# Mixing loop rewoven, gate bias added on VectorE, dense experts' U and V chunks streamed in pairs

**Profiler page.** How to read it: one execution, slowest core, us unless ns; L and a number is a source line. 1 busy time by engine, 2 the same in 40 slices (tenths; PEclk the granted TensorE clock), 3 DMA queues, 4 the chain that set the end, 5 groups by cost and what they waited for, 6 DMA issues and landing times.

```text
span 3157.8 us, 24718 instructions
## 1 busy us (share of the span) xinstructions
PE 2905.1 (92%) x7592; PEld 1368.9 (43%) x7592; DVE 2249.0 (71%) x4394; ACT 545.5 (17%) x1465; POOL 1354.2 (43%) x1083
## 2 busy tenths in 40 slices
PE   6886989889899897999999999989999999999997
PEld 4553544444444443444444444434444444434443
DVE  0001134978879658898888888878878878878888
ACT  2222222221221221111111111111111111211112
POOL 1010002677777765034454444534544434444543
PEclk9887999898998999999999999999999999999998
DMA  7778658576675677579999999999999999999997
GB/s 287 297 259 298 201 177 282 163 217 198 188 245 168 198 213 242 215 286 398 396 406 412 396 415 402 395 403 363 385 406 391 400 397 360 391 400 373 405 404 283
DMA packets 361699, 1003.71 MB, mean 318 GB/s; under 512 B 36888, under 2 KB 209560, under 8 KB 292960
## 3 DMA queue, kind: packets, MB, share of 16 engines
q0 software_dynamic: 94496, 555.81, 43.7%
q1 hardware_dynamic: 250560, 412.77, 38.1%
q10 hardware_dynamic: 16512, 33.55, 2.7%
HBM read 937.02 MB, written 65.01 MB: 317 GB/s over the span
## 4 chain that ended last, share of the span: by engine, by line
PE 59%; DMA 15%; DVE 11%; SPq 2%; issue 2%; ACT 2%; DVEq 0%; ACTq 0%
PE bank L943 26%; DMA region<-in_peer_u_t 14%; PE bank L930 13%; PE bank L922 7%; PE bank L909 4%; PE bank L890 3%; PE bank L872 1%; PE bank L825 1%; PE bank L807 1%; PE bank L920 1%; DVE region L1225 1%; SPq L681 1%; DVE nmax L1147 1%; DVE region L1339 1%; DVE region L1336 1%
## 5 line engine op out<-in xcount | busy, mean ns | idle before, releaser
L790 POOL DMA_INDIRECT region<-in_peer_uv,chosen x512 | 816.1, 1594 | 1061.6 <-DVE region L1393 864.0
L930 PE MATMUL bank<-region 128*128 128x512 f32 x2048 | 907.4, 602 | 59.8 <-DMA region<-in_peer_u_t 53.7
L943 PE MATMUL bank<-region 128*128 128x512 f32 x2048 | 884.1, 592 | 0.0
L775 POOL DMA_INDIRECT expert_gate_scratch<-region x512 | 508.2, 992 | 484.9 <-DVE region L1344 275.8
L1393 DVE SCALAR_TENSOR_TENSOR region<-region,coef 128x1024 f32<-128x1024 f32 x512 | 655.7, 1281 | 9.2
L930 PEld LDWEIGHTS bank<-region 128*128 128x128 f32 x2048 | 392.4, 193 | 569.7 <-issue 553.7
L1378 DVE CUSTOM_DVE_ANT_0 region<-region 128x1024 f32<-128x1024 f32 x512 | 606.7, 1218 | 30.3 <-DMA region<-in_peer_uv,chosen 30.0
L943 PEld LDWEIGHTS bank<-region 128*128 128x128 f32 x2048 | 389.1, 190 | 489.8 <-issue 488.4
L909 PE MATMUL bank<-region 128*128 128x512 f32 x512 | 235.4, 615 | 44.5 <-ACT region L1025 42.3
L1055 ACT ACTIVATE gelu<-dots 128x2 f32<-128x2 f32 x256 | 52.1, 204 | 1173.6 <-DVE dots L1378 1173.5
L1410 DVE TENSOR_TENSOR region<-region 128x512 f32<-128x512 f32 x128 | 88.3, 690 | 210.9 <-ACT region L1063 210.8
(11 more groups left out here) (140 smaller groups left out, 1849.7 us busy)
## 6 DMA issues: line engine op xcount, KB each, us to landing
region<-in_w_gate SPq DMA_DIRECT2D x64, 1024.0 KB
region<-key_weight_scratch SPq DMA_DIRECT2D x64, 1024.0 KB
region<-in_peer_uv SPq DMA_DIRECT2D x128, 512.0 KB, 17.8
region<-in_peer_u_t SPq DMA_DIRECT2D x128, 512.0 KB, 21.1
expert_gate_scratch<-region ACTq DMA_DIRECT2D x8, 4096.0 KB, 21.3
region<-in_w_out SPq DMA_DIRECT2D x32, 1024.0 KB
region<-expert_gate_scratch SPq DMA_DIRECT2D x128, 256.0 KB, 23.7
region<-in_bias_table SPq DMA_DIRECT2D x8, 1538.0 KB, 8.7
```

Source lines behind the costliest of these rows:

```text
L775: pool.indirect_dma_start(gates_of, bass.IndirectOffsetOnAxis(cell[:, r % CELLS, at:at + 1], 0), cell_gate[:, r % CELLS, at:at + 1], None) ...
L790: pool.indirect_dma_start(rows_uv[:, n % RING, :], None, peer_uv[:, :], bass.IndirectOffsetOnAxis(chosen[:, n:n + 1], 0)).then_inc(rows_in ...
L930: last = nc.tensor.matmul(bank[:, 0:DT], u_rows[c % NU][:, k, :], h2T_dense[:, k, :], start=(k == 0), stop=(k == KC - 1))
L943: last = nc.tensor.matmul(bank[:, :], a_rows[c % NA][:, t * P:(t + 1) * P], v_rows[c % NV][:, half * BANK:(half + 1) * BANK], start=(q == ...
```

**Old kernel.**

| | value |
|---|---|
| time, median of 3 runs | 3170.26 us (3145.49 to 3171.2) |
| time of the profiled execution | 3159.64 us |
| its span | 3157.8 us |
| TensorE (PE) busy | 2905.1 us, 92% |
| VectorE (DVE) busy | 2249.0 us, 71% |
| GpSimd (POOL) busy | 1354.2 us, 43% |
| stretch 1550 to 3100 us (experts): PE, DVE busy; DMA share and rate | 1498.4 us, 1280.7 us; 0.99, 395 GB/s |
| stretch 500 to 1350 us (mixing): PE, DVE busy; DMA share and rate | 771.6 us, 665.7 us; 0.65, 207 GB/s |
| a VectorE add of a 128x512 bank into SBUF (line 1422) | mean 689 ns |

**Reference program.**

```python
D_MODEL, SEQ, PEER_HEADS, N_KEYS, PEER_TOPK = 1024, 1024, 8, 128, 16   # all float32
def reference(x, ...):
    h = rmsnorm(x, norm1_g)
    q, k, v, u = split(h @ w_in)                          # 512 | 128 | 128 | 512
    o_attn = windowed_gqa(q, k, v, sink_logits)           # |t - s| <= 128
    o_pool = pool_mixer(u, pool_w, pool_scale)            # windows 2, 4, 8, 16
    gates = sigmoid(h @ w_gate + b_gate)                  # 2 x 1024 channels
    merged = gates[0] * (o_attn @ w_branch[0]) + gates[1] * (o_pool @ w_branch[1])
    x = x + merged @ w_out
    h2 = rmsnorm(x, norm2_g)
    # 8 heads: two sets of 128 key scores, top 16 of each, top 16 of the 256 sums
    idx, gate = product_key_top16(h2 @ w_query, sub_keys)  # softmax over the 16
    act = gelu(einsum('thkd,td->thk', u_table[idx], h2)) * gate   # 16384 experts
    x = x + einsum('thk,thkd->td', act, v_table[idx])
    return rmsnorm(x, norm_final_g)
```

**Patch.** Projection: the folding inputs get two buffers and two semaphores, are loaded behind the first part of w_in, and for tile 0 are used behind the q projection. Mixing: the small constants are loaded ahead of the streams. The gates' bias is no longer a matmul: it is broadcast into SBUF and added by VectorE as it reads each gate bank, and ScalarE takes one sigmoid over all 2048 channels; gate banks move from the ring `turns` to the ring `b_dve`. The transpose of h2 is put ahead of the attention, the turn of the merged tile ahead of gate 0. Experts: U and V tables are laid out with two chunks side by side, so that each load has 8 KB rows (1 MB); U has 6 chunk buffers instead of 5, and the load queue is ordered by groups of four chunks. The diff, cut:

```diff
-            wqT_sb = take(2 * D).rearrange("p (s n) -> p s n", s=2)
-            skT_sb = take(2 * N_KEYS).rearrange("p (s n) -> p s n", s=2)
+            wqT_sb = [take(2 * D).rearrange("p (s n) -> p s n", s=2) for _ in range(2)]
+            skT_sb = [take(2 * N_KEYS).rearrange("p (s n) -> p s n", s=2) for _ in range(2)]
...
                     def load_fold(t):
-                        if t:
-                            fold.filled(sp, t - 1, 3)
-                        sp.dma_start(wqT_sb, w_query_t[rows(t), :].rearrange("p (s n) -> p s n", s=2)
-                                     ).then_inc(fold_in, 16)
-                        sp.dma_start(skT_sb, sub_keys_t[rows(t), :].rearrange("p (s n) -> p s n", s=2)
-                                     ).then_inc(fold_in, 16)
+                        if t > 1:
+                            fold.filled(sp, t - 2, 3)
+                        sp.dma_start(wqT_sb[t % 2], w_query_t[rows(t), :].rearrange("p (s n) -> p s n", s=2)
+                                     ).then_inc(fold_in[t % 2], 16)
...
                     sp.dma_start(ident[:, :], identity).then_inc(const_in, 16)
                     sp.dma_start(gain[:, :], norm1_g.partition_broadcast(P)).then_inc(const_in, 16)
-                    load_fold(0)
                     for part, (at, n) in enumerate(IN_PARTS):
                         sp.dma_start(win_sb[:, :, at:at + n], w_in[:, at:at + n].rearrange("(k p) n -> p k n", p=P)
                                      ).then_inc(win_in[part], 16)
+                        if part == 0:
+                            load_fold(0)
...
-                        for c in range(2):
-                            fold_keys(t, c)
+                        if t:
+                            for c in range(2):
+                                fold_keys(t, c)
                         by_act.emptied(pe, t, HT + 1)
                         project(t, by_act, Q, 0)
+                        if t == 0:
+                            for c in range(2):
+                                fold_keys(t, c)
...
+        merged = gates[:, 0:D]
...
-        NU, NV, NG, NA, PER = 5, 6, 5, 5, 4
+        NU, NV, NG, NA, PER = 6, 6, 5, 5, 4
         GROUPS_OF = N_KEYS // PER
-        stream_order, turn_order = [], []
+        stream_order, turn_order, bank_order = [], [], []
         for i in range(TILES + 2):
-            now, before, routed = i < TILES, 1 <= i <= TILES, i >= 2
-            for kind, t, c in (("h2T", i - 2, 0), ("h2T", i - 2, 1), ("key", i - 2, 0), ("key", i - 2, 1),
-                               ("gate", i, 0), ("gate", i, 1), ("key", i - 2, 2), ("gate", i, 2),
-                               ("mT", i - 1, 0), ("mT", i - 1, 1), ("out", i - 1, 0), ("out", i - 1, 1),
-                               ("key", i - 2, 3), ("gate", i, 3)):
+            for kind, t, c in (("h2T", i - 2, 0), ("h2T", i - 2, 1), ("key", i - 2, 0),
+                               ("branch", i - 1, 0), ("branch", i - 1, 1), ("branch", i - 1, 2), ("branch", i - 1, 3),
+                               ("key", i - 2, 1), ("gate", i, 2), ("gate", i, 3), ("key", i - 2, 2),
+                               ("mT", i - 1, 0), ("mT", i - 1, 1), ("gate", i, 0), ("out", i - 1, 0), ("out", i - 1, 1),
+                               ("key", i - 2, 3), ("gate", i, 1)):
                 if 0 <= t < TILES:
                     if kind in ("key", "gate", "out"):
                         stream_order.append((kind, t, c))
-                    if kind != "out":
+                    if kind in ("gate", "out", "branch"):
+                        bank_order.append((kind, t, c))
+                    else:
                         turn_order.append((kind, t, c))
         stream_at = {what: n for n, what in enumerate(stream_order)}
         turn_at = {what: n for n, what in enumerate(turn_order)}
+        bank_at = {what: n for n, what in enumerate(bank_order)}
 
         last = len(stream_order)
...
-        v_rows = [take(D) for _ in range(NV)]
+        v_twice = [take(2 * D) for _ in range(NV // 2)]
+        v_rows = [v_twice[c // 2][:, c % 2 * D:(c % 2 + 1) * D] for c in range(NV)]
         gate_rows = [take(DT) for _ in range(NG)]
-        u_rows = [U_AT[:, i * D:(i + 1) * D] for i in range(4)] + [A_AT[:, 0:D]]
-        u_rows = [at.rearrange("p (k n) -> p k n", k=KC) for at in u_rows]
-        a_rows = [A_AT[:, D + i * DT:D + (i + 1) * DT] for i in range(NA)]
+        u_twice = [U_AT[:, 0:2 * D], U_AT[:, 2 * D:4 * D], H_AT[:, 2 * D:4 * D]]
+        u_rows = [u_twice[c // 2][:, c % 2 * D:(c % 2 + 1) * D].rearrange("p (k n) -> p k n", k=KC)
+                  for c in range(NU)]
+        a_rows = [A_AT[:, i * DT:(i + 1) * DT] for i in range(NA)]
         sums = [region4[:, t * D:(t + 1) * D] for t in range(DENSE)]
         acc = x1
...
-        b_dve = Ring(psum[4:6], sem("b_dve_full"), sem("b_dve_free"), 6)
+        b_dve = Ring(psum[4:6], sem("b_dve_full"), sem("b_dve_free"), 2)
...
-                def load_u(c):
-                    if c >= NU:
-                        u_ring.filled(sp, 0, c - NU)
-                    sp.dma_start(u_rows[c % NU], peer_u_t[rows(c), :].rearrange("p (k n) -> p k n", k=KC)
-                                 ).then_inc(u_in[c % NU], 16)
+                def load_u(two):
+                    if 2 * two >= NU:
+                        u_ring.filled(sp, 0, 2 * two + 1 - NU)
+                    slot = two % (NU // 2)
+                    sp.dma_start(u_twice[slot], peer_u_t[rows(two), :]).then_inc(u_in[slot], 16)
 
                 def load_gate_rows(c):
                     if c >= NG:
                         sp.wait_ge(gated_ready, c - NG + 1)
                     sp.dma_start(gate_rows[c % NG], gates_by_expert[rows(c), :]).then_inc(gate_rows_in[c % NG], 16)
 
-                def load_v(c):
-                    if c >= NV:
-                        v_ring.filled(sp, 0, SUMS * ((c - NV) // PER) + SUMS - 1)
-                    sp.dma_start(v_rows[c % NV], peer_uv[rows(c), D:2 * D]).then_inc(v_in[c % NV], 16)
+                def load_v(two):
+                    if 2 * two >= NV:
+                        v_ring.filled(sp, 0, SUMS * ((2 * two + 1 - NV) // PER) + SUMS - 1)
+                    slot = two % (NV // 2)
+                    sp.dma_start(v_twice[slot], peer_v2[rows(two), :]).then_inc(v_in[slot], 16)
 
...
+                sp.dma_start(band_sb, band).then_inc(mconst_in, 16)
+                sp.dma_start(sink[:, :], sink_logits.partition_broadcast(P)).then_inc(sink_in, 16)
+                sp.dma_start(pw_sb, pool_w.rearrange("g c d -> c g d")).then_inc(mconst_in, 16)
+                sp.dma_start(ps_sb[:, :], pool_scale).then_inc(mconst_in, 16)
+                load_hT(0)
                 for n in range(SWITCH):
                     load_stream(n)
-                load_hT(0)
-                sp.dma_start(sink[:, :], sink_logits.partition_broadcast(P)).then_inc(sink_in, 16)
-                sp.dma_start(band_sb, band).then_inc(mconst_in, 16)
-                sp.dma_start(pw_sb, pool_w.rearrange("g c d -> c g d")).then_inc(mconst_in, 16)
-                sp.dma_start(ps_sb[:, :], pool_scale).then_inc(mconst_in, 16)
-                sp.dma_start(pick[0:4, :, :], quarter.rearrange("k (c n) -> k c n", c=4)).then_inc(gate_bias_in, 16)
-                sp.dma_start(gate_bias[0:4, :], b_gate).then_inc(gate_bias_in, 16)
+                sp.dma_start(gate_bias, b_gate.partition_broadcast(P)).then_inc(gate_bias_in, 16)
...
-                for c in range(4):
-                    load_u(c)
-                turns.filled(sp, 0, turn_at["key", TILES - 1, 2])
-                load_u(4)
+                for two in range(2):
+                    load_u(two)
                 turns.filled(sp, 0, turn_at["key", TILES - 1, 3])
+                load_u(2)
                 load_sparse(0)
                 for t in range(DENSE):
                     sp.wait_ge(scattered[t], 16 * HK)
                 for c in range(NG):
                     load_gate_rows(c)
-                for c in range(NU, N_KEYS):
-                    load_u(c)
-                    load_gate_rows(c)
-                    if c >= NV:
-                        load_v(c)
+                for g in range(GROUPS_OF):
+                    for c in range(PER * g, PER * g + PER):
+                        if c % 2 and c + NU < N_KEYS:
+                            load_u((c + NU) // 2)
+                        if c + NG < N_KEYS:
+                            load_gate_rows(c + NG)
+                    for c in range(PER * g + NV, PER * g + NV + PER, 2):
+                        if c < N_KEYS:
+                            load_v(c // 2)
                     for s in range(1, SPARSE):
-                        if c == chunk_at(s * TILE_PAIRS - 16):
+                        if g == chunk_at(s * TILE_PAIRS - 16) // PER:
                             load_sparse(s)
-                        if c == chunk_at(s * TILE_PAIRS + 20):
```

(131 more changed lines are left out.)

21 lines of the change are left out of this document (10 added, 11 removed).

**Outcome.** Faster: a run takes 5.3% less time than it did.

The changed kernel takes 2991.06 us (median; 2989.67 to 2998.15) where the kernel before took 3161.3 us beside it: ratio 0.947, 95% interval 0.942 to 0.952. The profiled execution took 2992.01 us, its span is 2990.1 us.

The account below looks back on a forecast made before the run. The prediction took TensorE to carry the kernel, with VectorE limiting the gain in mixing tiles that route. It summed 3170 - 40 (experts) - 25 (projection) - 70 (mixing) = 3035, with friction 3045 us, range 2995 to 3105.

Parts of the forecast that it names:

- 40 us forecast: Expert stage: issuing U loads ahead of the waiting V load takes back 40 of 53.7 us of U waits.
- the three chunks: Expert stage: U chunks 4g+7 to 4g+9, whose loads stand behind that of V chunk 4g+6, which waits for V group g.
- a quarter of the wait was written off: Expert stage: only 40 of the 53.7 us taken back, as transfers are 99% busy there.
- 25 us forecast: Projection stage: double-buffered key folding removes most of 29.1 us of TensorE waits, 25 us.
- 70 us forecast: Mixing stage: about 115 us leave TensorE in waits and bias matmuls, but VectorE's load limits the gain to 70 us.
- tiles of 110 us: Mixing tiles that route: VectorE busy 90 and 98 of 110 us, so a tile can fall to 97 or so.
- The 10 us of friction: Allowance for the new bank order, raising the forecast from 3035 to 3045 us.
- the forecast's way to a slower kernel: Mixing: gate banks wait for VectorE between routing steps, some 20 us in each of eight tiles; 3235 us; slower 0.03.

**Why the prediction was wrong: stalls priced at their own length, and a wrong limit in the mixing.**

The forecast was 3045 us (2995 to 3105), 125 us below the 3170 us then read for the kernel before; measured were 2991 us against 3161 us, a gain of 170 us. So of the 54 us between 3045 and 2991, 9 are the kernel before, whose median came out lower with a fourth run, and 45 are gain that was not forecast.

The main cause of the gain is that most of TensorE's stalls on loads went: its waits for U chunks fell from 53.7 to 7.8 us, those for the folding inputs from 29.1 us to nothing, and the two stages in which they lay lost 113 of the 168 us that the span fell. The main cause of the miss is that the forecast took each of these waits at no more than its own length. The matmuls behind a stall ran at the half clock, so 80 us of idle time were worth 113 us.

- **Experts: right cause, size missed (40 us forecast, 70 measured).** The forecast said that U loads stand behind the wait of a V load, and that is so: the kernel before with only the queue's order changed took 3092 instead of 3156 us, its waits for U fell from 53.7 to 1.1 us and the stage from 1863 to 1790 us, no longer than the changed kernel's 1793. Its remark that TensorE wants the three chunks within a few microseconds was loose: they are wanted about 14, 21 and 55 us after the end of the V group, and the second is the one most often late, as its load takes some 25 us to land. Two steps of the sum were mis-sized. First, a quarter of the wait was written off because the transfers were 99% busy; that share was no limit, for without the stalls the stretch moved 412 instead of 395 GB/s. Second, the stall was priced at its own length. The stage's busy time fell by 18.2 us for the same 4096 matmuls, all of it in the U products behind the waits, with 33.5 us less at the half clock (1.2 of 2.4 GHz). So 52 us of idle time were worth 70 us.
- **Rows of 8 KB were not named as a gain, rightly.** With the pairs loaded in 4 KB rows the changed kernel took 2996 us, 5 us more than with 8 KB rows, which the intervals do not tell apart. Pairs and a sixth buffer do help where the order is the old one: the changed kernel with the old order took 3008 us, with 20 us of waits for U left.
- **Projection: the same step, the wait at its own length (25 us forecast, 43 measured).** Double-buffering the folding inputs alone, in the kernel before, took the stage from 266.6 to 222.3 us: 29.8 us of idle time, and 14.5 us of busy time with the same 744 matmuls, as the time at the half clock fell from 46.1 to 17.9 us.
- **The clock.** A product of 592 ns took up to 1193 ns where the granted clock was 0.50, right behind a stall of 7.71 us. The Trainium skill, page "TensorE: Matmul & The Clock Gate", section "Terms", puts the penalty at the throttled time times (1 - K/N), half of it at the half clock. The traces agree with estimates by that rule to about 2 us: 26.4 us less at the half clock in the projection would be 13.2 us (busy time fell by 14.3), and 33.5 us less in the experts 16.7 us (18.2).
- **Mixing: the step that failed in kind (70 us forecast, 55 measured).** The forecast took tiles of 110 us from windows that it had cut itself, and let each fall to 97 us as TensorE's waits and the bias matmuls left. The period from one tile's first attention product to the next was 129.8 us in the four tiles with full routing, and it stayed at 129.4 us. TensorE's work in such a tile fell by 6 to 10 us and its idle time rose by as much: the waits removed, 42.3 us for the transposed h2 among them, came back as 32.9 us before the output product and 31.4 us before the branch product, both until VectorE empties a bank. At one of these places the bank of a gate was full at 659.5 us and emptied at 685.3 us, behind VectorE's routing steps. With the bias matmuls put back (5 us of TensorE work per tile) such a tile grew by about 1 us; with 9 us more VectorE work it grew by 7 to 10 us. So VectorE's queue bounds these tiles, although it is busy for only 110 of 129.5 us. The 55 us came from elsewhere: 21.5, 6.0 and 16.4 us in the first three tiles, where little or nothing is routed and TensorE is the limit (the wait for the constants and the bias matmuls), and 9.5 us behind the last tile's attention. That the stage's total came within 15 us of the forecast is luck.
- **The 10 us of friction** from the new order of banks were not seen apart from that. A new bank order that stalls TensorE by 20 us per tile, the forecast's way to a slower kernel, did not show as a loss: no fully routed tile got longer.
- **What stays open.** Of a fully routed tile of the changed kernel VectorE is busy for 110 us and waits for TensorE for about 11 us, 6.5 of them for a gate bank. Of the other 9 us 0.7 are waits of VectorE for its own instructions, the rest has no named wait in the trace. Whether a different place of the gate adds between the routing steps would shorten the tile was not tried.

**What to carry to other kernels.**

Look at a load queue for a load that waits long and stands ahead of loads that are wanted early: moving it gave 73 us of stage time here (64 us by the medians of the whole kernel), bigger rows nothing that could be measured. Price a stall of TensorE with the matmuls that run at the half clock behind it: in two stages here a wait was worth 1.35 to 1.5 times its length (70 for 52 us in the experts, 44 for 30 us in the projection). Before summing removed waits, measure the period of the loop between two equal marks and ask which queue sets it; where that is another engine's, a removed wait only moves. And read an experiment tile by tile: putting the bias matmuls back cost 36.5 us of mixing time, almost what a stage bound by TensorE would lose, while four of its tiles hardly took part.

**What was unexpected of the hardware.**

A transfer share of 99% went with room to spare: the stretch moved 395 GB/s before and 412 GB/s with the order of issue alone changed. The Trainium skill, page "DMA: Bandwidth & Descriptors", section "Bandwidth", advises to batch transfers to 1 MiB or more for at least 75% of the peak. No gain from that was visible here: with the new order, transfers of 512 KB (4 KB rows) gave expert stages of 1790 and 1795 us, and those of 1 MB (8 KB rows) 1793 us. They ran beside a gather queue that carries three quarters of the bytes; no run here has such a load queue to itself. And an engine that is 85% busy (VectorE, 110 of 129.5 us) set the pace of the loop: 9 us more of its work came through at 6.7 to 9.5 us per tile.
